# Weight transfers of 1 MiB with 8192-byte rows in a ring of eight pairs, and row operands reordered by small products

## The edit

A pair of chunks (1 MiB) is now one transfer with 128 rows of 8192 bytes. The ring has 8 pairs, later 10, and SP waits for the pair four before (three near the end). A pair is loaded at the place of its first half's use and its slot is free when the later half is used; a new pair takes the slot that is free first. PE still works chunk by chunk, each chunk being one half of every row.

The launch cuts the weights by the same code with `CW = 2048`, so a partition of a pair now holds two neighbouring input features of each half. Operands that multiply such weights have to stand in the same order: the condition, the rows of u, oa, ob, u2 and the last `merged` and `hidden` are put into it by four small products each with strided columns of the identity, written to PSUM and copied back by DVE (for u2 the copy is the addition that POOL made before). The identity and `b_ada` are loaded from ACT's queue. Some small tensors share memory to make room.

```diff
-CW = 1024
-RAW = 15
-MORE = 4
+CW = 2048
+CH = 1024
+PAIRS = 8
+MORE = 2
-IN_FLIGHT, IN_FLIGHT_AT_END, AT_END = 8, 5, 40
+IN_FLIGHT, IN_FLIGHT_AT_END, AT_END = 4, 3, 20
+def first_uses():
+    out = []
+    for kind, index, first, count in ORDER:
+        for c in range(first, first + count):
+            if (kind, index, c // 2, 1) not in out:
+                out.append((kind, index, c // 2, 1))
+    return out
+UNITS = first_uses()
+MOVED = ("c", "u_rows", "ln_c", "oa", "ob", "merged", "u2", "hidden")
+def slots():
+    slot, leaves = [], []
+    holds = {}
+    for m in range(len(UNITS)):
+        free = m if m < PAIRS else (PAIRS + m - GROWN if GROWN <= m < GROWN + MORE else None)
+        if free is None:
+            free = min(holds, key=lambda q: DONE[holds[q]])
+        leaves.append(holds.get(free))
+        slot.append(free)
+        holds[free] = m
+    return slot, leaves
...
+        def half_of(t, n):
+            at = CH * (CHUNK_OF[n] % 2)
+            return t[SLOT[PAIR[n]]][:, at:at + CH]
...
-                before = n - (IN_FLIGHT if n < CHUNKS - AT_END else IN_FLIGHT_AT_END)
+                before = m - (IN_FLIGHT if m < len(UNITS) - AT_END else IN_FLIGHT_AT_END)
                 if before >= 0:
                     sp.wait_ge(landed[SLOT[before]], 16 * (FILLS[before] + 1))
-                sp.dma_start(raw[SLOT[n]][:], a["w"][n, :, :]).then_inc(landed[SLOT[n]], 16)
+                sp.dma_start(raw[SLOT[m]][:], a["w"][m, :, :]).then_inc(landed[SLOT[m]], 16)
...
+            def move(unit):
...
+                src = home_of(unit).rearrange("p (j h i) c -> p j h i c", h=2, i=2)
+                dst = moved(unit).rearrange("p (j r i) c -> p j r i c", r=2, i=2)
+                of_row = c_("ident").rearrange("p (q r) -> p r q", r=2)
+                for h in range(2):
+                    for r in range(2):
+                        ins = mm(dst[HALF * h:HALF * h + HALF, :, r, :, :], of_row[:, r, :], src[:, :, h, :, :],
+                                 start=True, stop=True)
+                ins.then_inc(turned, 1)
```

More of the change, by code:

```diff
@@ L112 @@
 LAST = {"o": 3, "down": NFF - 1}
-UNITS = weave()
+ORDER = weave()
+def first_uses():
[7 more added lines that the diff above has]
+MOVED = ("c", "u_rows", "ln_c", "oa", "ob", "merged", "u2", "hidden")
 HEAD_JOBS = ["rows", "ret_scores", "scores", "ret_out", "probs_t", "attend"]
@@ L130, in emit, with move @@
                 due.remove(item)
-    last_before_merge = [u[:2] for u in UNITS].index(("pa", 0)) - 1
-    for number, (kind, index, first, count) in enumerate(UNITS):
+    def move(chunk, name, part):
+        at(chunk, "turn", name, part)
+        at(chunk, "use", name, part)
+    move(0, "c", 0)
+    emit(0)
+    last_before_merge = [u[:2] for u in ORDER].index(("pa", 0)) - 1
+    for number, (kind, index, first, count) in enumerate(ORDER):
         if (kind, index) in (("pa", 0), ("a", 0)):
             emit(1 << 30)
+        if (kind, index) == ("pa", 0):
+            move(n, "oa", 0)
+            emit(n)
         for c in range(first, first + count):
@@ L154, in schedule @@
                         at(n + 5 + k, stage, norm)
+                    if norm == 0:
+                        for part in range(2):
+                            move(n + 8, "u2", part)
             emit(n)
@@ L186, in schedule @@
                 at(n + 5, "u_own", index - 4)
+            if unit == ("ada", 7):
+                for part in range(2):
+                    move(n + 12, "u_rows", part)
+            if unit == ("pa", 0):
+                move(n + 3, "ob", 0)
+            if unit == ("pb", 2):
+                for part in range(2):
+                    move(n + 4, "ln_c", part)
+            if unit == ("pb", 3):
+                move(n + 5, "merged", 0)
+            if unit == ("b", NFF - 1):
+                move(n + 5, "hidden", 0)
             if unit == ("ada", 23):
@@ L195 @@
 SCHEDULE = schedule()
-CHUNKS = sum(u[3] for u in UNITS)
+CHUNKS = sum(u[3] for u in ORDER)
 MERGE0 = next(e[1] for e in SCHEDULE if e[0] == "chunk" and e[2] == "pa")
[L199 to L203, removed]
+PAIR_AT = {u[:3]: m for m, u in enumerate(UNITS)}
+PAIR = [PAIR_AT[e[2], e[3], e[4] // 2] for e in SCHEDULE if e[0] == "chunk"]
+DONE = [max(n for n in range(CHUNKS) if PAIR[n] == m) for m in range(len(UNITS))]
+GROWN = PAIR[MERGE0] + PAIRS
+def slots():
[9 more added lines that the diff above has]
+    return slot, leaves
+SLOT, LEAVES = slots()
+FILLS = [SLOT[:m].count(SLOT[m]) for m in range(len(UNITS))]
+CHUNK_OF = [e[4] for e in SCHEDULE if e[0] == "chunk"]
 WHOLE = [e[2] not in TILES for e in SCHEDULE if e[0] == "chunk"]
@@ L207 @@
 SPLIT_NO = {n: k for k, n in enumerate(SPLIT_CHUNKS)}
-LEAVES = [n - RAW if n < GROWN else n - RAW - MORE for n in range(CHUNKS)]
 AHEAD = [min(CHUNKS, n + 1 + (LEAD if n < MERGE0 else LATE_LEAD)) for n in range(CHUNKS)]
@@ L212 @@
 SPLITS = [[m for m in range(AHEAD[n - 1] if n else LEAD, AHEAD[n]) if not WHOLE[m]] for n in range(CHUNKS)]
-ADDED_NO = {e[1:]: k for k, e in enumerate(e for e in SCHEDULE if e[0] == "use" and e[1] not in ("ada", "a"))}
+ADDED_NO = {e[1:]: k for k, e in enumerate(e for e in SCHEDULE if e[0] == "use" and e[1] not in ("ada", "a") + MOVED)}
 ROWS_NO = {e[1:]: k for k, e in enumerate(e for e in SCHEDULE if e[0] == "rows_of")}
 TURN_NO = {e[1:]: k for k, e in enumerate(e for e in SCHEDULE if e[0] == "turn")}
-GROUP_NO = {u[:2]: k for k, u in enumerate(u for u in UNITS if u[0] not in TILES + KMAJOR and u[2] == 0)}
+GROUP_NO = {u[:2]: k for k, u in enumerate(u for u in ORDER if u[0] not in TILES + KMAJOR and u[2] == 0)}
 TILE_NO = {e[1:]: k for k, e in enumerate(e for e in SCHEDULE if e[0] == "tile")}
-ADA_NO = {g: k for k, g in enumerate(u[1] for u in UNITS if u[0] == "ada" and u[2] == 0)}
-SIG_NO = {u[:2]: k for k, u in enumerate(u for u in UNITS if u[0] in ("ga", "gb") and u[2] == 0)}
+ADA_NO = {g: k for k, g in enumerate(u[1] for u in ORDER if u[0] == "ada" and u[2] == 0)}
+SIG_NO = {u[:2]: k for k, u in enumerate(u for u in ORDER if u[0] in ("ga", "gb") and u[2] == 0)}
 ROW_GROUPS = {k: u for u, k in GROUP_NO.items()}
@@ L269, in build @@
     raw_at = top[0]
-    raw = [place(f"raw{s}", [P, CW]) for s in range(RAW)]
-    w_lo = [place(f"w_lo{s}", [P, CW], F32R, offset=raw_at + s * CW * 4) for s in range(RAW)]
-    w_hi = [place(f"w_hi{s}", [P, CW], F32R) for s in range(HI)]
+    raw = [place(f"raw{s}", [P, CW]) for s in range(PAIRS)]
+    w_lo = [place(f"w_lo{s}", [P, CW], F32R, offset=raw_at + s * CW * 4) for s in range(PAIRS)]
+    w_hi = [place(f"w_hi{s}", [P, CH], F32R) for s in range(HI)]
     consts = place("consts", [P, N_CONST])
@@ L282, in build @@
     for s in range(MORE):
-        raw.append(place(f"raw{RAW + s}", [P, CW], offset=x_at + s * CW * 4))
-        w_lo.append(place(f"w_lo{RAW + s}", [P, CW], F32R, offset=x_at + s * CW * 4))
+        raw.append(place(f"raw{PAIRS + s}", [P, CW], offset=x_at + s * CW * 4))
     u_hi_at = top[0]
@@ L304, in build @@
     g_ret = place("g_ret", [P, H, R])
+    g_exp_at = top[0]
     g_exp = place("g_exp", [P, H, R])
@@ L314, in build @@
     att = place("att", [P, 3, R])
+    probs_at = top[0]
     probs = place("probs", [R, NK])
+    f_rows = place("f_rows", [2 * H, T], offset=probs_at)
     probs_t = place("probs_t", [P, 5, R])
@@ L323, in build @@
     o_ret = place("o_ret", [P, H, R])
-    o_cen = place("o_cen", [P, H, R])
-    o_sq = place("o_sq", [P, H, R])
+    f_hl_at = top[0]
+    f_hl = place("f_hl", [P, (KD - 1) * 2 * H + P], F32R)
+    o_cen = place("o_cen", [P, H, R], offset=f_hl_at)
+    o_sq = place("o_sq", [P, H, R], offset=g_exp_at)
     oa = place("oa", [P, H * R + PAD])
@@ L330, in build @@
     w_f = place("w_f", [P, KD, H])
-    f_hl = place("f_hl", [P, (KD - 1) * 2 * H + P], F32R)
     b_f = place("b_f", [P, H])
-    f_rows = place("f_rows", [2 * H, T])
     f_z = place("f_z", [P, 3, H])
@@ L393, in sem @@
             return ctx.enter_context(nc.semaphore(name))
-        landed = [sem(f"landed{s}") for s in range(RAW + MORE)]
+        landed = [sem(f"landed{s}") for s in range(PAIRS + MORE)]
         hi_made, lo_made, used = sem("hi_made"), sem("lo_made"), sem("used")
@@ L434, in build @@
             sem(n) for n in ("centered", "rstd_made", "normed", "y_scaled", "first_summed", "sq_mean_made"))
-        u2_mul, u2_made, x1_mul, x1_made = (sem(n) for n in ("u2_mul", "u2_made", "x1_mul", "x1_made"))
+        u2_mul, x1_mul, x1_made = (sem(n) for n in ("u2_mul", "x1_mul", "x1_made"))
         a_taken_out, hist, conv_step, conv_made, conv_kept, gelu_made = (
@@ L471, in turned_cols, with home_of, moved @@
             return turned_bank(unit)[:, 0:GB * width].rearrange("p (k c) -> p k c", c=width)
+        def home_of(unit):
+            kind, part = unit
+            if kind == "c":
+                return c_silu_of[:, 0:KD * 2].rearrange("p (k c) -> p k c", c=2)
+            if kind == "ln_c":
+                return ln_c[:, 8 * part:8 * part + 8, :]
```

(103 more changed lines are left out.)

## The computation

```python
mod = silu(c) @ w_ada + b_ada          # shift1, scale1, gate1, shift2, scale2, gate2
u = x * (1 + scale1) + shift1
proj = u @ w_in                        # FoX q,k,v,f; retention q,k,v,g; gates gA, gB
oA = forgetting_attention(q, k, v, log_sigmoid(f), paged_cache)
oB = group_norm(retention(rope(q), rope(k), v, state)) * silu(g)
merged = sigmoid(gA) * (oA @ w_pa) + sigmoid(gB) * (oB @ w_pb)
x = LN(ALPHA * x + gate1 * (merged @ w_o))
u2 = x * (1 + scale2) + shift2
a, b = split(u2 @ w_up)
h = gelu(causal_dwconv3(a)) * b
x = LN(ALPHA * x + gate2 * (h @ w_down))
```

## Where the time went without the edit

| | |
|---|---|
| time, median of 3 | 1148.39 us (1147.99 to 1149.95) |
| span of the profiled execution, core 5, the slowest | 1181.6 us |
| spans of the eight cores in it | 1157.5 (core 2) to 1181.6 us |
| granted PE clock, core 2 and core 5 | 0.982 and 0.955 |
| bytes read from memory, one core | 371.19 MB |
| PE busy on core 5 | 965.9 us (82%) |
| chain that ended last, share of weight transfers | 66% |

### Profiler output for the unedited kernel

How to read it: one execution, slowest core, us unless ns; L and a number is a source line. 1 busy time by engine, 2 the same in 40 slices (tenths; PEclk the granted TensorE clock), 3 DMA queues, 4 the chain that set the end, 5 groups by cost and what they waited for, 6 DMA issues and landing times.

```text
span 1181.6 us, 12967 instructions; the slowest of 8 cores (1157.5 to 1181.6 us)
## 1 busy us (share of the span) xinstructions
PE 965.9 (82%) x4926; PEld 424.1 (36%) x4926; DVE 184.2 (16%) x368; ACT 185.1 (16%) x365; POOL 133.3 (11%) x340
## 2 busy tenths in 40 slices
PE   5668689999999999999998777776777677776775
PEld 0016176555556666766652112211111111111112
DVE  1001122122223222323122102100000000000003
ACT  0001132221223222323221001100000000000002
POOL 2110220200101010101022000210111011110110
PEclk9798998888889999999999999999999999999999
DMA  9999999898999999999999999999999999999996
GB/s 264 331 326 329 322 326 324 268 297 263 286 286 314 330 331 322 334 323 327 329 329 324 332 327 327 332 328 323 333 327 328 328 325 327 329 331 327 290 333 223
DMA packets 104374, 373.90 MB, mean 316 GB/s; under 512 B 12114, under 2 KB 13822, under 8 KB 104184
## 3 DMA queue, kind: packets, MB, share of 16 engines
q1 hardware_dynamic: 103080, 370.08, 96.9%
q0 software_dynamic: 1088, 2.89, 0.9%
q10 hardware_dynamic: 144, 0.11, 0.0%
HBM read 371.19 MB, written 1.84 MB: 316 GB/s over the span
## 4 chain that ended last, share of the span: by engine, by line
DMA 66%; PE 30%; issue 1%; DVE 1%; ACT 1%; SPq 1%; POOL 0%; ACTq 0%; DVEq 0%
DMA raw<-in_w 66%; PE bank L1179 28%; PE bank L1290 1%; PE bank L1185 1%; DVE w_lo L930 0%; POOL x L608 0%; ACT w_hi L756 0%; DVE r L930 0%; ACT k_swap L756 0%; PE bank L1382 0%; SPq L518 0%; DVE u_lo L930 0%; SPq L533 0%; ACT u_hi L756 0%; SPq L517 0%
## 5 line engine op out<-in xcount | busy, mean ns | idle before, releaser
L1179 PE MATMUL bank<-raw,rows 128*64 128x512 f32 x1152 | 310.8, 637 | 80.0 <-DMA raw<-in_w 77.9
L1179 PE MATMUL bank<-raw,c_silu_of 128*32 128x512 f32 x768 | 163.7, 637 | 46.3 <-DMA raw<-in_w 46.0
L1179 PE MATMUL bank<-u_lo,w_hi 128*128 128x266 f32 x512 | 158.5, 309 | 13.8 <-DVE w_lo L930 13.8
L1179 PEld LDWEIGHTS bank<-raw,rows 128*64 128x64 f32 x1152 | 64.6, 139 | 264.1 <-DMA raw<-in_w 193.2
L1179 PE MATMUL bank<-u_hi,w_hi 128*128 128x266 f32 x512 | 152.6, 298 | 0.0
L1179 PE MATMUL bank<-u_hi,w_lo 128*128 128x266 f32 x512 | 152.5, 298 | 0.0
L1179 PEld LDWEIGHTS bank<-u_lo,w_hi 128*128 128x128 f32 x512 | 103.9, 203 | 61.0 <-issue 57.1
L756 ACT ACTIVATE row_buf<-bank 128x512 f32<-128x512 f32 (+1 forms) x77 | 45.3, 590 | 510.8 <-PE bank L1179 510.8
L1179 PE MATMUL bank<-raw,hidden 128*64 128x512 f32 x352 | 94.9, 617 | 36.9 <-DMA raw<-in_w 36.1
L930 DVE TENSOR_TENSOR w_lo<-raw,w_hi 128x1024 fp32r<-128x1024 f32 x64 | 81.2, 1272 | 244.5 <-ACT w_hi L756 239.2
L1179 PEld LDWEIGHTS bank<-u_hi,w_hi 128*128 128x128 f32 x512 | 104.3, 204 | 0.0
(11 more groups left out here) (233 smaller groups left out, 507.4 us busy)
## 6 DMA issues: line engine op xcount, KB each, us to landing
raw<-in_w SPq DMA_DIRECT2D x696, 512.0 KB, 12.6
x<-in_x SPq DMA_DIRECT2D x1, 2128.0 KB, 23.8
consts<-in_consts SPq DMA_DIRECT2D x1, 656.0 KB, 12.1
state<-in_state POOLq DMA_DIRECT2D x1, 512.0 KB, 10.1
out_ret_prompt<-state_p SPq DMA_DIRECT2D x1, 512.0 KB, 8.1
out_ret_sample<-state SPq DMA_DIRECT2D x1, 512.0 KB, 8.3
out_kv_new<-kv_own SPq DMA_DIRECT2D x1, 336.0 KB, 6.3
consts<-in_consts SPq DMA_DIRECT2D x1, 282.0 KB, 14.3
```

The costliest lines, as they stand in the source:

```text
L1179: return nc.tensor.matmul(out, lhsT, rhs, start=start, stop=stop, skip_group_check=True)
```

## A guess before measuring

The prediction took the stream of weights to bound the kernel nearly everywhere. From 1148.4 us it took 5 us for faster bytes and added 1.5 us, with a tail of 1.3 us named: 1145 us, range 1131 to 1156 us.

## Timing with the edit

Change in run time: -1.2%.

The changed kernel took 1136.01 us (median of 4 runs, 1133.39 to 1137.74), the kernel before 1148.87 us beside it (4 runs). The ratio is 0.9884, 95% interval 0.9865 to 0.9903: 1.2% faster, some 13 us. The profiled execution took 1134.33 us, its cores' spans are 1121.0 to 1132.4 us.

The account below looks back on a forecast made before the run.

Parts of the forecast that it names:

- The direction: Whole kernel: faster by over 0.2%, given 0.48; within 0.2%, 0.25; slower by over 0.2%, 0.27.
- the cost of the rest of the change: End of the kernel: 1.5 us added in the sum, with the reordering moves taken as covered by the ring.
- Faster stream, 0.45% of 1130 us, 5 us: Whole weight stream: half the 4096-byte packets go, saving a fixed cost with each, 5 us of some 1130 us of streaming.
- fits a memory limit rather than a packet's cost: Stretches with PE full and 72% busy: DMA engines full at 328 to 329 GB/s in both, which keeps the packet term small.
- No more gain where PE is full: From 200 to 300 us: PE is full, so even costlier packets would bring no more gain there; no size given.
- The ring stays ahead, and the moves hide at about a microsecond each: Along the stream: the ring's 8 MiB, some 25 us of stream, cover reordering moves of about a microsecond each.
- A tail of 1.3 us, since the last megabyte lands as a whole: Kernel's end: both last chunks run after the last megabyte lands; the earlier one's 1.3 us head start becomes tail.
- The way to the other side: Where PE is always busy: rate unmoved, held pairs leave the ring too short, stream stops some 4 us, 1154 us.

Follow-up runs that it names:

- new profile: The kernel before, unchanged, profiled once more for an execution with no disturbed die: 1154.97 us.

## Looking back

### Why the prediction was right, and where its steps were not

The main cause of the 1.2% is the length of a row: with rows of 4096 bytes put back into the changed kernel its ratio to the kernel before went from 0.9884 to 1.0036 and the stream behind 600 us on core 3 from 342 to 331 GB/s. The number of transfers isn't it (348 in both). That run also gave the two halves of a pair a place of their own in memory; but with the memory laid out as changed, and fetched 4096 bytes at a time by twice the transfers, the bytes came at 326 GB/s. Short rows are what the two slow kernels have in common.

The forecast was 1145 us with a range of 1131 to 1156, and faster; 1136 us lies in the range. The direction (given 0.48), the way (bytes come faster) and the warning that PE would give no more where it is full were right. That the time lies in the range is owed to the width of the range: the sum was 9 us off, since the main term was put at less than a third of its size, and the cost of the rest of the change, put at 1.5 us, was more likely some 5. Its steps:

- *Faster stream, 0.45% of 1130 us, 5 us.* This is the term that was mis-sized. Short rows put back alone cost 1.5 to 1.7% of the time, 17 to 19 us. The rate rose from 330 to 341 GB/s where the stream is free (behind 600 us, mean of eight cores), 3.3%. An estimate packet by packet, with 16 engines full: 16 x 4096 B / 330 GB/s = 198.6 ns for the short one, 16 x 8192 B / 341 GB/s = 384.4 ns for the long one. Two short ones take 397.2, so joining them saves 12.8 ns, where 1 or 2 ns were assumed. What failed is the reading behind it: that the same rate in two stretches with full DMA engines "fits a memory limit rather than a packet's cost". A constant rate is just what a fixed cost per packet gives as well, so the rows could not tell the two apart. The Trainium skill, in "DMA: Bandwidth & Descriptors", section "Why small descriptors are slow (HBM only)", gives a fixed cost of about 3 cycles to each packet, beside one cycle for every 32 bytes, and calls joining packets worth it only up to 256 bytes. By these figures two packets of 4096 bytes take 262 cycles and one of 8192 takes 259, 1.1% less, an estimate; the measured 3.3% is three times that, and the measurement decides.
- *No more gain where PE is full.* Right, and it weighs more than the prediction made of it. From the first head's product of query and state to the last head's both kernels took the same time on core 3, 370.5 and 370.4 us, with PE busy for 295.6 of the 300 us from 300 to 600 in both. The transfer queue's waits for PE between 100 and 600 us rose from 145.6 to 343.9 us. With one of the three products of each key and value block left out, the changed kernel's ratio fell from 0.9884 to 0.9764, 12 to 14 us, and those waits to 39.2 us; the kernel before gained nothing measurable by the same cut (0.9971, interval 0.9918 to 1.0023). So about as much again as the change brought is held back by PE, mostly between 150 and 600 us.
- *The ring stays ahead, and the moves hide at about a microsecond each.* Not quite. Between 100 and 150 us the transfer queue waited 22.9 us for PE to finish with slots on core 3, where before it was 1.1 us, and from 100 to 220 us PE waited 13.4 us for weights, where it was 7.3. The changed kernel reached the merge of the branches 5.6 us later on core 3 (612.1 for 606.5 us): 2.8 us were lost before the first head's product of query and state, and 2.9 at the merge itself: there the reordering of `oa` starts at 609.2 us and the product that waits for its copy at 612.1, since DVE first ends a reciprocal of 1.2 us for a gate. How the early loss divides between pairs that land and leave as a whole and the added reorderings wasn't tried. With rows of 4096 bytes, when no faster stream hides it, the new structure reached the merge at 614.7 to 620.5 us on the eight cores, where the kernel before was there at 604.5 to 608.5, and came out at 1.0036 of the kernel before, interval -0.2% to +0.9%. By the medians, 1159.10 for 1153.39 us, it costs some 5 us; the interval alone doesn't show it.
- *A tail of 1.3 us, since the last megabyte lands as a whole.* It was not seen. From the last product that had waited for weights to the queue's store of y the median of the eight cores is 13.7 us in both kernels. From the last chunk's products to the queue's store of y it is 9.40 us before and 9.39 after on core 2. The rows that the prediction took for the last two chunks were followed by one more; in the two profiles compared here the data is there by then, and the last three chunks go at the pace of PE and the turning of finished rows. (The sum added 1.5 us for this tail of 1.3; it does not say what the other 0.2 is. And near the end 3 MiB are in flight, for 2.5 before, not the same.)
- *The way to the other side* (the rate stays and the ring is too short, so that the stream stops, 1154 us or 0.5% slower) is close to what the run with rows of 4096 bytes made real: rate about unchanged (331 for 330 GB/s), 1159 us where the kernel before took 1153, with 20.0 us of the queue's time spent on waits for slots between 100 and 150 us on core 3. With the longer rows the faster stream more than made up for it.

How the gain adds up on core 3, in the two profiles: from 600 us on, 178.2 MB were left before and 176.5 after (the 373.9 MB of all transfers less the rates times the stretches up to 600 us). An estimate: at 330 GB/s the first is 540 us, at 342 the second is 516: 24 us. Of these, 19 come from the rate and 5 from the bytes loaded sooner. The spans differ by 26.4 us, in two executions whose times differ by 20.6 us (1154.97 and 1134.33); timed side by side it is 13 us. The kernel before was some 4 us slower on the occasion of its new profile, which may be part of the rest; the other part stays open.

### What to carry to other kernels

Where a profile shows all DMA engines full at a constant rate, that rate isn't proof that memory is the limit: count the packets, and try longer rows. (This is one kernel and one step, from 4096 to 8192 bytes; rows longer still weren't tried.) Then ask which stretches are free to take the faster stream. The wait that the transfer queue has most of tells it: for landing, the stream is the limit; for a slot, PE is. Here the stretch in which PE was just keeping pace gave nothing back. The longer rows put the weights' features in another order, so the operands that multiply them had to be reordered too; here that was eleven reorderings of four small products each. And larger pieces leave fewer slots to a ring of the same size: count what the structure costs by itself, with the old row length, as was done here.

### What the runs showed of the hardware that was not expected

- Rows of 4096 bytes leave 3% of the rate on the table with all eight cores streaming: 328 to 332 GB/s against 338 to 342 a core. The Trainium skill's "HBM Reference", section "Specifications (TRN2)", puts a core's share of memory at about 358 GB/s. The highest core here had 342 over 500 us, below that.
- Transfers into 64 neighbouring partitions at a time, the same bytes in the same 8192-byte rows, ran at 234 GB/s over the span of the slowest core for 329, with both halves queued one behind the other; the kernel took 1608 us. On the eight cores it was 221 to 234 GB/s in the first 300 us and 240 to 285 from 600 to 1100 us, with a DMA share of 0.99 to 1.03. The Trainium skill, "SBUF — State Buffer", section "Door 1: The DMA port swizzle", says that partitions 0 to 63 reach only 8 of SBUF's 16 ports, with a ceiling of about 218 GB/s. The measured rates begin near that and lie above it later; whether the two halves overlap then isn't known. That the ports are the cause was not tried, for instance with every second partition.
- Every transfer also wrote 16 packets of under 512 bytes: 5568 fewer of them with 348 fewer transfers, exactly 16 each.
